# Three gated feed-forward chunks of a two-block transformer program as Strassen-Winograd products

## The chip, the cores and the metric

One core of a Trainium2 chip runs the whole program as one launch. The metric is device time in microseconds; three runs of the kernel before took 2245.39 to 2246.35 us, median 2246.18. In the profile PE is TensorE's matmuls and PEld its weight loads, DVE VectorE, ACT ScalarE, POOL GpSimd, SP the SyncE queue that issues the weights' DMAs.

## The reference

Two transformer blocks over 512 tokens of width 1024, in float32. The second block has two layers, each a mixer and a gated feed-forward net:

```python
def swiglu_ffn(x, w_gate_up, w_down):
    gu = x @ w_gate_up
    gate, up = gu[..., :FFN_HIDDEN], gu[..., FFN_HIDDEN:]
    return (jax.nn.silu(gate) * up) @ w_down

...
        x = layer_norm(DN_ALPHA * x + h, ln_g[i, 0], ln_b[i, 0])
        x = layer_norm(DN_ALPHA * x + swiglu_ffn(x, ffn_w_gate_up[i], ffn_w_down[i]), ln_g[i, 1], ln_b[i, 1])
```

`FFN_HIDDEN` is 2816, so `w_gate_up` is 1024 x 5632. All else of the program (a first block with two attentions, a recurrent mixer, a latent attention) is the same in both kernels.

## The kernel before, in words

Activations lie transposed in SBUF, features on the 128 partitions and 512 tokens along the free axis; `x` has `KD` = 8 such tiles. A float32 product is made of three float32r matmuls: each operand is split into a high half (rounded to float32r by a ScalarE copy) and a low half (the difference, by VectorE), and high x high, high x low and low x high are summed in one PSUM bank (L462 to L464).

A `Job` is one weight matrix cut into tiles of 128 output columns; the jobs of a stage run one after the other in `Gemm`. A hidden dimension of 22 tiles is worked in three chunks (`CHUNKS`, L3235) of 6, 8 and 8: `up00`, `down00`, `up01`, `down01`, `up02`, `down02` in layer 0, `up10` to `up12` in layer 1. An up job takes gate and up tiles alternately, so a chunk of 8 has 16 tiles, that is 8 pairs; a tile has 8 row blocks, 24 matmuls of 512 columns. Near a layer norm (`norms` of L3474) the last four tiles ahead and the first four behind run in halves of 256 tokens.

Each tile's weights are a `Part`: 1024 columns of float32 per partition (8 blocks of 128). SyncE's queue loads the parts in their order into three raw buffers (`Weights.load`, L225), each waiting until the low half of the part three before is made. `split_high` (L433, ScalarE) and `split_low` (L441, VectorE) turn a raw part into one of five slots of `w_hi` and `w_lo` (`SLOTS`); part g goes into the slot of part g - 5, so it is split as soon as that one's last matmul has ended (`freed_at_once`, behind the epilogue of that tile). TensorE waits for `lo` of a part at its first matmul (L459) and for the bank (L457). Plain jobs use six banks in turn, the norms the other two.

The epilogue of an up job is `SiluTimes` (L725): behind the gate tile ScalarE writes Silu(bank) to `tmp_r`; behind the up tile VectorE multiplies it with the bank into `tmp_y` (L754), ScalarE copies that to `hid_hi` (L744), VectorE makes `hid_lo` (L756). The down job's first tile waits for each of these row blocks (`hidden_ready`, L3400); its epilogue adds the bank to `x` (L693).

Every engine runs its own list in order; what else a stage does is hung in by hooks, called before or behind a numbered sub. GpSimd's list is the hooks' `gpsimd` one behind the other: sums and low halves for the norms (L1050 to L1063), later the rotary embedding. `Rope` makes its table on VectorE, one step behind each of 13 subs from `start_of(up00) + 9` on (L3491).

Of the kernel before, what the change touches and what calls it, by code (L numbers as in the profile page):

```python
# [8 lines left out]
F32 = mybir.dt.float32  # L9
# [46 lines left out]
class Core:  # L56


    def __init__(self, nc, ctx):
        self.nc, self.ctx, self.counters, self.stage_no = nc, ctx, {}, 0  # L60
# [7 lines left out]
    def ps(self, ctx, name, shape):  # L68
        return ctx.enter_context(self.nc.psum_tensor(f"{name}_{self.stage_no}", shape, F32))

# [127 lines left out]

class Part:


    def __init__(self, g, kt, tiles, pieces, width):
        self.g, self.kt, self.tiles, self.pieces, self.width, self.n = g, kt, tiles, pieces, width, kt * tiles * width
        assert self.n <= KD * P


class Weights:
# [4 lines left out]
    def __init__(self, core, ctx):  # L212
        self.parts, self.arrivals, self.issued = [], [0] * self.LOADS, 0
        self.raw = [core.sb(ctx, f"w32_{n}", [P, KD * P]) for n in range(self.LOADS)]
        self.landed = [core.sig(f"w_landed{n}") for n in range(self.LOADS)]
        self.hi, self.lo, self.used = core.sig("w_hi_ready"), core.sig("w_lo_ready"), core.sig("w_used")

    def add(self, kt, tiles, pieces, width=P):
        part = Part(len(self.parts), kt, tiles, pieces, width)
        self.arrivals[part.g % self.LOADS] += 16 * len(pieces)  # L220
        part.arrival = self.arrivals[part.g % self.LOADS]
        self.parts.append(part)
        return part

    def load(self, e, g):  # L225
        part, slot = self.parts[g], g % self.LOADS
        if g >= self.LOADS:
            e.wait_ge(*self.lo.at(g - self.LOADS + 1))
        for k0, kt, at, width, src in part.pieces:
            t, col = divmod(at, part.width)  # L230
            first = t * part.kt * part.width
            dst = self.raw[slot][:, first:first + part.kt * part.width].rearrange("p (k n) -> p k n", n=part.width)
# [3 lines left out]
            e.dma_start(dst, src).then_inc(self.landed[slot].sem, 16)  # L236

    def loads_before(self, e, g):
        g = min(g, len(self.parts))
        for n in range(self.issued, g):  # L240
            self.load(e, n)
        self.issued = max(self.issued, g)


class Job:
# [23 lines left out]
    def factors(self, g, s, k):  # L269

        (w_hi, w_lo), at = g.split_of(self.part(s.u)), (s.u % self.group * self.kt + k) * P
        hi, lo = (x[:, s.cols] for x in self.operand(s, k))
        return (w_hi[:, at:at + P], hi), (w_hi[:, at:at + P], lo), (w_lo[:, at:at + P], hi)

# [31 lines left out]
class Sub:  # L306


    def __init__(self, job, u, cols, group=1):
        self.job, self.u, self.cols, self.group = job, u, cols, group  # L310
        self.starts = [job.starts(u, k) if cols.start == 0 else None for k in range(job.kt)]
        self.ends = [job.ends(u, k) if cols.stop == T else None for k in range(job.kt)]


class Gemm:
# [5 lines left out]
    def __init__(self, core, ctx, jobs, norms=(), first_parts=9, slots=5, few_banks=None, bank=None, given=0, few_first=None,  # L321
# [15 lines left out]
        while n < len(tiles):  # L337
            behind = next((name for name in norms if starts[name] == n + EDGE), None)
            ahead = next((name for name in norms if starts[name] == n), None)
            if behind or ahead:  # L340
                self.edges[behind or ahead, "tail" if behind else "head"] = len(self.subs)
                for h in range(2):
                    for i in range(EDGE):
                        group = 1 if behind else (EDGE, 2)[h] if i == 0 else 0 if i < (EDGE, 2)[h] else 1
                        self.subs.append(Sub(*tiles[n + i], HALVES[h], group))
                n += EDGE
            else:
                j, u = tiles[n]
                together = j.together if isinstance(j, TokenJob) else 2 if (j, u) == (pair, 0) else 1
# [6 lines left out]
        for n, s in enumerate(self.subs):  # L356
            few = (few or s.job is few_banks) and not (s.job is pair and s.u == 2)
            b = n % (self.FEW if few else States.ROOM if s.job is few_first else self.BANKS)
            s.n, s.acc, s.before = n, self.bank[b][:, s.cols], before.get(b)
            before[b] = s  # L360
# [9 lines left out]
            if not s.ends[-1]:  # L370
# [32 lines left out]
    def finished(self, s):  # L403

        return self.weights.used.at(s.ends[-1].g + 1) if s.ends[-1] else self.partial.at(s.partial)
# [23 lines left out]

    def first_parts(self):  # L430
        return self.weights.parts[self.first + self.given:min(self.first + self.SLOTS, self.end)]

    def split_high(self, e, part):  # L433
        w = self.weights
        e.wait_ge(w.landed[part.g % w.LOADS].sem, part.arrival)
        if part.g >= self.first + self.SLOTS:
            e.wait_ge(*w.used.at(part.g - self.SLOTS + 1))
        e.activation(self.split_of(part)[0][:, 0:part.n], w.raw[part.g % w.LOADS][:, 0:part.n], ACT.Copy)\  # L438
         .then_inc(w.hi.sem, 1)

    def split_low(self, e, part):  # L441
        w = self.weights
        e.wait_ge(*w.hi.at(part.g + 1))
        w_hi, w_lo = self.split_of(part)
        e.tensor_tensor(w_lo[:, 0:part.n], w.raw[part.g % w.LOADS][:, 0:part.n], w_hi[:, 0:part.n].bitcast(F32),  # L445
                        ALU.subtract).then_inc(w.lo.sem, 1)

    def multiply(self, e, group, between):
# [3 lines left out]
        for k in range(kt):  # L452
            between(group[0].n + len(group) * k / kt, group[0].n + len(group) * (k + 1) / kt)
            for s in group:
                j, part = s.job, s.starts[k]
                if k == 0 and s.before:
                    e.wait_ge(*s.before.job.epilogue.emptied(self, s.before))  # L457
# [12 lines left out]
    def run(self, *hooks):  # L470
# [5 lines left out]
        def _(e):  # L476
            for hook in hooks:
                hook.sync_first(e)
            w.loads_before(e, self.end + w.LOADS)
# [11 lines left out]
        def _(e):  # L491
# [3 lines left out]
            for s in self.subs:  # L495
                if s.group:
# [4 lines left out]
        def _(e):  # L501
# [6 lines left out]
            for s in self.subs:  # L508
                for n in range(s.n, s.n + s.group):
# [6 lines left out]
                    for part in self.freed_in(n):  # L516
                        self.split_high(e, part)
                s.job.epilogue.scalar(e, self, s)
# [8 lines left out]
        def _(e):  # L527
# [6 lines left out]
            for s in self.subs:  # L534
                for n in range(s.n, s.n + s.group):
# [6 lines left out]
                    for part in self.freed_in(n):  # L542
                        self.split_low(e, part)
                s.job.epilogue.vector(e, self, s)
# [12 lines left out]
class Hook:  # L557
# [27 lines left out]
    def gpsimd(self, e):  # L585
        return

# [137 lines left out]
class SiluTimes(Epilogue):  # L725
# [9 lines left out]

    def scalar(self, e, g, s):
        i = s.u // 2
        if s.u % 2 == 0:
            e.wait_ge(*g.finished(s))
            g.dve_through(e, s.n - 3)  # L740
            e.activation(self.gate[:, i % 2, s.cols], s.acc, ACT.Silu).then_inc(g.act.sem, 1)  # L741
# [4 lines left out]
    def vector(self, e, g, s):  # L746
# [7 lines left out]
        e.tensor_tensor(y, self.gate[:, i % 2, s.cols], s.acc, ALU.mult).then_inc(g.made.sem, 1)  # L754
# [2403 lines left out]
def plan(core, A):  # L3158
# [43 lines left out]
    for layer, mixed in enumerate(("even_w_out_2", "mla_w_out_2")):  # L3202
# [7 lines left out]
        for c, (first, n) in enumerate(CHUNKS):  # L3210
            add(f"up{layer}{c}", 2 * n, KD,
                lambda u, first=first, up=up: columns(up, u % 2 * FFN2 + (first + u // 2) * P, KD)(0))
# [201 lines left out]
def even_out_to_end(core, ctx, A, o, out):  # L3414
# [63 lines left out]
    end.place(g, core.stat_bank, J["down11"], J["up12"], (J["last0"], J["last1"]), g.dve_of(g.last_sub(J["up10"], 11)))  # L3478
# [12 lines left out]
    rope = Rope(core, ctx, A, values_at, g.start_of(J["up00"]) + 9)  # L3491
# [26 lines left out]
    for quad in range(4):  # L3518
# [5 lines left out]
        else:  # L3524
# [3 lines left out]
    split.attention = mla  # L3528
    g.late = range(g.start_of(J["v1"]), g.start_of(J["mix1"]))
    g.run(states, RopeLoad(rope, states.dve.of("lo3")), ffn.first_norm, ffn.second_norm, kv_norm, RopeFirst(rope), q_norm, rope, mla,  # L3530
          odd.first_norm, end)
# [167 lines left out]
def second_block(core, A, o, out):  # L3699
    recurrence(core, o)  # L3700
    with ExitStack() as p:
        even_out_to_end(core, p, A, o, out)
# [3 lines left out]
def transformer_program(nc, A, out):  # L3706
    with ExitStack() as ctx:
# [7 lines left out]
        second_block(core, A, o, out)  # L3715
# [22 lines left out]
```

## Time and profile before

| | us |
|---|---|
| median of 3 runs | 2246.18 |
| profiled execution, its own time | 2248.02 |
| its span, first to last instruction | 2246.3 |
| PE busy, share of the span | 2184.9, 97% |
| DVE, ACT, POOL busy | 1036.7, 842.4, 243.5 |

The granted clock of TensorE was 0.992 of full speed over the span. Busy time of PE counts a matmul's latency, and matmuls overlap; how fast they follow each other is read from the starts in a timeline.

### The profile page before, as it was taken

The page shows a single profiled execution, that of the slowest core. Times are in us where ns is not written, and L with a number is a line of the kernel's source. Part 1 is how long each engine was busy: PE and PEld are TensorE (multiplying, and loading weights), DVE is VectorE, ACT ScalarE, POOL GpSimd, SP SyncE. Part 2 cuts the span into 40 slices and gives each one's busy share as a digit, 9 for nine tenths or more (in the row PEclk, how much of TensorE's full clock was granted, in tenths as well). Part 3 has the DMA queues.
Part 4 walks back from the last instruction along what each step waited for, and adds up shares of the span by engine and source line. Part 5 has one row for each costly group of instructions (what it writes and reads, how often), then busy time and mean ns, then how long its engine had stood idle before and what let it go on. Part 6 is the DMA issues. An engine that isn't in the chain of part 4 may idle for free.

```text
span 2246.3 us, 34926 instructions
## 1 busy us (share of the span) xinstructions
PE 2184.9 (97%) x14575; PEld 1791.7 (80%) x14575; DVE 1036.7 (46%) x1704; ACT 842.4 (38%) x1480; POOL 243.5 (11%) x327
## 2 busy tenths in 40 slices
PE   8999999999999999988999999999999999999998
PEld 7777778888888887867878888888976779888887
DVE  5243436454344345556547443333535555333335
ACT  5354444342232235234334323222446644222231
POOL 4000000000000011102314100000422214000000
PEclk9999999999999999989999999999999999999999
DMA  5312123233333323200013233333232212333321
GB/s 171 85 57 57 48 67 103 85 94 94 99 98 94 85 86 85 76 21 2 3 30 100 83 115 94 96 96 100 69 82 67 71 47 83 106 103 103 93 86 65
DMA packets 341336, 179.65 MB, mean 80 GB/s; under 512 B 44151, under 2 KB 332069, under 8 KB 341181
## 3 DMA queue, kind: packets, MB, share of 16 engines
q1 hardware_dynamic: 338860, 171.54, 27.2%
q0 software_dynamic: 2320, 5.89, 0.9%
q8 instruction: 116, 1.90, 0.3%
q14 instruction: 40, 0.32, 0.0%
HBM read 172.40 MB, written 2.11 MB: 78 GB/s over the span
## 4 chain that ended last, share of the span: by engine, by line
PE 45%; DVE 2%; POOL 1%; ACT 1%; issue 1%; DMA 0%; DVEq 0%; POOLq 0%; ACTq 0%
PE bank L462 13%; PE bank L464 13%; PE bank L463 13%; PE bank L1405 2%; PE bank L1431 1%; PE bank L1417 1%; POOL x L1063 0%; ACT w_hi L438 0%; PE bank L923 0%; PE bank L2933 0%; POOL act_lo L972 0%; PE bank L2941 0%; DVE w_lo L445 0%; DMA mla_swapped<-mla_qr 0%; DVE o L967 0%
## 5 line engine op out<-in xcount | busy, mean ns | idle before, releaser
L462 PE MATMUL bank<-act_hi,w_hi 128*128 128x512 f32 (+1 forms) x1960 | 737.0, 376 | 10.5 <-DVE w_lo L445 3.3
L464 PE MATMUL bank<-act_hi,w_lo 128*128 128x512 f32 (+1 forms) x1960 | 714.6, 365 | 0.0
L463 PE MATMUL bank<-act_lo,w_hi 128*128 128x512 f32 (+1 forms) x1960 | 714.4, 364 | 0.0
L445 DVE TENSOR_TENSOR w_lo<-w,w_hi 128x1024 fp32r<-128x1024 f32 (+2 forms) x327 | 400.2, 1225 | 404.5 <-ACT w_hi L438 404.3
L438 ACT ACTIVATE w_hi<-w 128x1024 fp32r<-128x1024 f32 (+1 forms) x328 | 336.6, 1028 | 342.2 <-PE bank L464 326.6
L462 PEld LDWEIGHTS bank<-act_hi,w_hi 128*128 128x128 f32 x1960 | 370.7, 189 | 84.2 <-issue 17.5
L464 PEld LDWEIGHTS bank<-act_hi,w_lo 128*128 128x128 f32 x1960 | 370.7, 189 | 60.1
L463 PEld LDWEIGHTS bank<-act_lo,w_hi 128*128 128x128 f32 x1960 | 371.4, 190 | 53.7 <-issue 1.0
L462 PE MATMUL bank<-hid_hi,w_hi 128*128 128x512 f32 (+1 forms) x672 | 249.5, 371 | 0.0
L463 PE MATMUL bank<-hid_lo,w_hi 128*128 128x512 f32 (+1 forms) x672 | 247.9, 369 | 0.0
L464 PE MATMUL bank<-hid_hi,w_lo 128*128 128x512 f32 (+1 forms) x672 | 247.8, 369 | 0.0
L693 DVE SCALAR_TENSOR_TENSOR x<-x,bank 128x512 f32<-128x512 f32 (+1 forms) x116 | 68.5, 592 | 228.0 <-PE bank L464 228.0
L462 PEld LDWEIGHTS bank<-hid_hi,w_hi 128*128 128x128 f32 x672 | 126.5, 188 | 22.7 <-issue 0.8
L464 PEld LDWEIGHTS bank<-hid_hi,w_lo 128*128 128x128 f32 x672 | 126.6, 188 | 21.3
L463 PEld LDWEIGHTS bank<-hid_lo,w_hi 128*128 128x128 f32 x672 | 126.6, 188 | 21.2
L1455 DVE TENSOR_REDUCE neg_max<-bank 128x1 f32<-128x128 f32 (+3 forms) x128 | 62.4, 488 | 115.5 <-PE bank L3289 42.3
L1487 ACT ACTIVATE probs_T<-bank 128x128 f32<-128x128 f32 (+3 forms) x128 | 55.9, 437 | 124.8 <-PE bank L1417 124.0
L744 ACT ACTIVATE hid_hi<-tmp_y 128x512 fp32r<-128x512 f32 (+1 forms) x48 | 28.6, 596 | 194.3 <-DVE tmp_y L754 194.3
L754 DVE TENSOR_TENSOR tmp_y<-tmp_r,bank 128x512 f32<-128x512 f32 (+1 forms) x48 | 30.8, 641 | 111.0 <-PE bank L464 108.2
L1494 ACT ACTIVATE probs<-bank,neg_max 128x128 f32<-128x128 f32 (+3 forms) x128 | 67.3, 526 | 24.3 <-DVE neg_max L1455 22.3
L741 ACT ACTIVATE tmp_r<-bank 128x512 f32<-128x512 f32 (+1 forms) x48 | 26.9, 561 | 131.9 <-PE bank L464 131.9
L972 POOL TENSOR_TENSOR act_lo<-x,act_hi 128x256 fp32r<-128x256 f32 x32 | 25.7, 804 | 355.8 <-ACT act_hi L1020 353.8
(440 smaller groups left out, 2352.4 us busy)
## 6 DMA issues: line engine op xcount, KB each, us to landing
w<-in_ffn_w_gate_up SPq DMA_DIRECT2D x88, 512.0 KB, 3.8
w<-in_w_in SPq DMA_DIRECT2D x41, 512.0 KB, 3.8
w<-in_w_up SPq DMA_DIRECT2D x32, 512.0 KB, 4.0
w<-in_w_down SPq DMA_DIRECT2D x32, 512.0 KB, 3.8
w<-in_ffn_w_down SPq DMA_DIRECT2D x32, 512.0 KB, 3.9
w<-in_even_w_in SPq DMA_DIRECT2D x28, 512.0 KB, 3.8
w<-in_ffn_w_down SPq DMA_DIRECT2D x16, 384.0 KB, 3.4
w<-in_w_out SPq DMA_DIRECT2D x8, 512.0 KB, 3.9
```

What stands on the lines that cost most here:

```text
L438: e.activation(self.split_of(part)[0][:, 0:part.n], w.raw[part.g % w.LOADS][:, 0:part.n], ACT.Copy)\
L445: e.tensor_tensor(w_lo[:, 0:part.n], w.raw[part.g % w.LOADS][:, 0:part.n], w_hi[:, 0:part.n].bitcast(F32), ALU.subtract).then_inc(w.lo.sem, 1)
L462: e.matmul(s.acc, *first, start=(k == 0), stop=False)
L463: e.matmul(s.acc, *second, start=False, stop=False)
L464: last = e.matmul(s.acc, *third, start=False, stop=(k == kt - 1))
L693: e.scalar_tensor_tensor(out=x, in0=x, scalar=self.alpha, in1=s.acc, op0=ALU.mult, op1=ALU.add)\
L744: e.activation(self.high(i)[:, s.cols], self.y[:, i % 2, s.cols], ACT.Copy).then_inc(g.act.sem, 1)
L754: e.tensor_tensor(y, self.gate[:, i % 2, s.cols], s.acc, ALU.mult).then_inc(g.made.sem, 1)
L1405: e.matmul(self.score[m % 2][:, 0:keys], self.queries(head)[:, P * i:P * i + P], self.keys(head)[:, 0:keys], start=True, stop=False)
L1455: e.tensor_reduce(self.neg_max[:, m % 4:m % 4 + 1], self.score[m % 2][:, 0:self.unit(m)[2]], AX.X, ALU.max, negate=True).then_inc(self.max ...
L1487: e.activation(self.probs_T[:, n % 3, 0:width], self.turned[n % 2][:, 0:width], ACT.Copy)\
L1494: e.activation(self.probs[:, m % self.RING, 0:keys], self.score[m % 2][:, 0:keys], ACT.Exp, bias=self.neg_max[:, m % 4:m % 4 + 1], accum_o ...
```

## The change

Chunks `up01`, `up02` and `up11` become `SevenJob`s. Gate tile and up tile of one pair are seen as a 2 x 2 matrix of blocks: a11, a12 are the gate's first and second four row blocks, a21, a22 the up tile's. The activations are 2 x 2 as well: b11, b12 the first four feature tiles for tokens 0 to 255 and 256 to 511, b21, b22 the last four. Seven block products (p1 to p7) with sums of blocks on either side give the four result blocks that eight products gave:

- the sums of activations T1 to T4 are made once per layer by GpSimd, and split by ScalarE and VectorE at four subs of the down job before;
- the sums of weights S1 to S4 are made by GpSimd for each pair;
- a pair's parts are a (a11, a12), b (S2, S1), c (S3, S4) and d (a22, 512 columns), split into the same five slots;
- ScalarE copies p1 from its bank (`kept`), VectorE adds the products up: the gate's two halves in `z` in SBUF, the up tile's two halves in place in PSUM, from which the multiplication reads them;
- a pair uses four banks, pairs alternate between two sets of four;
- a pair's two loads go to raw buffers 0 and 3 or 1 and 2; buffer 3 is new, in two pieces in freed SBUF (one is half of `tmp_r`, so these chunks have one gate buffer), and a load waits for the pair two before;
- the rotary table starts at `up00` + 5, and the end stage's rows are loaded behind `up11` and no longer behind `up10`.

```diff
+class PairPart(Part):
...
+        return {"a": [first], "b": [w.sums.at(4 * i + 2)], "c": [w.sums.at(4 * i + 4)], "d": [second]}[self.which]
...
+    def add_pair(self, kt, first, second):
+        rooms = self.pairs % 2, self.LOADS - self.pairs % 2
...
+        pair.loads[0].freed = [self.sums.at(4 * pair.i + 4), self.lo.at(pair.parts[0].g + 1)]
+        pair.loads[1].freed = [self.lo.at(pair.parts[3].g + 1)]
...
+            elif s.group:
+                four = [4 * (s.pair.i % 2) + i for i in range(4)]
...
+class SevenProducts(Hook):
...
+    def gpsimd(self, e):
...
+            for n in range(2):
+                e.tensor_tensor(self.y[:, n, :], core.AH[:, k + 4 * n, :].bitcast(F32), core.AL[:, k + 4 * n, :].bitcast(F32),
+                                ALU.add).then_inc(self.whole.sem, 1)
...
+            e.tensor_tensor(t1, b12, b11, ALU.subtract).then_inc(self.made.sem, 1)
+            e.tensor_tensor(t3, b22, b12, ALU.subtract).then_inc(self.made.sem, 1)
+            e.wait_ge(*self.made.at(4 * k + 1))
+            e.tensor_tensor(t2, b22, t1, ALU.subtract).then_inc(self.made.sem, 1)
+            e.wait_ge(*self.made.at(4 * k + 3))
+            e.tensor_tensor(t4, b21, t2, ALU.subtract).then_inc(self.made.sem, 1)
...
+            if before:
+                e.wait_ge(*w.sums.at(4 * i))
+                e.wait_ge(*w.lo.at(before.parts[1].g + 1))
+            else:
+                e.wait_ge(*self.made.at(16))
+            e.wait_ge(*w.landed_at(pair.loads[1]))
+            e.tensor_tensor(s1, a21, a22, ALU.add).then_inc(w.sums.sem, 1)
+            e.wait_ge(*w.landed_at(pair.loads[0]))
+            e.wait_ge(*w.sums.at(4 * i + 1))
+            e.tensor_tensor(s2, s1, a11, ALU.subtract).then_inc(w.sums.sem, 1)
+            if before:
+                e.wait_ge(*w.lo.at(before.parts[2].g + 1))
+            e.tensor_tensor(s3, a11, a21, ALU.subtract).then_inc(w.sums.sem, 1)
+            e.wait_ge(*w.sums.at(4 * i + 2))
+            e.tensor_tensor(s4, a12, s2, ALU.subtract).then_inc(w.sums.sem, 1)
...
+    def multiply(self, e, s, between):
...
+            for k in range(4):
+                high, low = x(k)
+                cols = slice(at * T + k * P, at * T + (k + 1) * P)
+                e.matmul(acc, w_hi[:, cols], high, start=k == 0, stop=False)
+                e.matmul(acc, w_hi[:, cols], low, start=False, stop=False)
+                last = e.matmul(acc, w_lo[:, cols], high, start=False, stop=k == 3)
...
+        if s is self.subs[0]:
+            e.wait_ge(*self.t_lo.at(4))
+        e.wait_ge(*w.lo.at(a.g + 1))
+        room(0)
+        product(p1, a, 0, plain(0, first)).then_inc(w.made.sem, 1)
+        room(1)
+        product(p2, a, 1, plain(1, first)).then_inc(w.used.sem, 1)
+        e.wait_ge(*w.lo.at(b.g + 1))
+        product(p6, b, 0, sums(1)).then_inc(w.made.sem, 1)
+        room(2)
+        product(p5, b, 1, sums(0)).then_inc(w.used.sem, 1)
+        e.wait_ge(*w.lo.at(c.g + 1))
+        product(p7, c, 0, sums(2)).then_inc(w.made.sem, 1)
+        e.wait_ge(*w.kept.at(i + 1))
+        product(p3, c, 1, plain(1, second)).then_inc(w.used.sem, 1)
+        e.wait_ge(*w.lo.at(d.g + 1))
+        room(3)
+        product(p4, d, 0, sums(3)).then_inc(w.used.sem, 1)
...
+    def scalar_pair(self, e, s):
...
+        e.wait_ge(*w.made.at(3 * i + 1))
+        if i:
+            e.wait_ge(*w.added.at(5 * i - 4))
+        e.activation(self.kept[:, :], self.halves(s.banks[0])[0], ACT.Copy).then_inc(w.kept.sem, 1)
+        for old in s.carried + s.pair.parts[0:1 if s.last else 2]:
+            for part in g.next_of(old):
+                g.split_high(e, part)
...
+    def vector_pair(self, e, s):
...
+        for old in s.carried[:1]:
+            for part in g.next_of(old):
+                g.split_low(e, part)
...
+        e.wait_ge(*w.made.at(3 * i + 2))
+        e.wait_ge(*w.kept.at(i + 1))
+        e.tensor_tensor(z[:, 0:3:2, :], p2_p6, spread(self.kept[:, :], 2), ALU.add).then_inc(w.added.sem, 1)
+        for old in s.carried[1:]:
+            for part in g.next_of(old):
+                g.split_low(e, part)
+        e.wait_ge(*w.made.at(3 * i + 3))
+        e.wait_ge(*w.added.at(5 * i + 1))
+        e.tensor_tensor(z[:, 3:5, :], p5_p7, spread(z[:, 2, :], 2), ALU.add).then_inc(w.added.sem, 1)
+        e.wait_ge(*w.added.at(5 * i + 2))
+        e.tensor_tensor(p5, p5, z[:, 4, :], ALU.add).then_inc(w.added.sem, 1)
+        e.wait_ge(*w.used.at(c.g + 1))
+        e.tensor_tensor(z[:, 1, :], p3, z[:, 3, :], ALU.add).then_inc(w.added.sem, 1)
+        for old in (a,) if s.last else (a, b):
+            for part in g.next_of(old):
+                g.split_low(e, part)
+        e.wait_ge(*w.used.at(d.g + 1))
+        e.tensor_tensor(p4, p4, z[:, 4, :], ALU.add).then_inc(w.added.sem, 1)
...
+            if layer == 0 and c or layer and c == 1:
+                jobs[f"up{layer}{c}"] = SevenJob(w, f"up{layer}{c}", 2 * n, KD, pieces)
...
-    rope = Rope(core, ctx, A, values_at, g.start_of(J["up00"]) + 9)
+    rope = Rope(core, ctx, A, values_at, g.start_of(J["up00"]) + 5)
+    splits = [g.start_of(J["down00"]) + 3 + k for k in range(4)]
```

`next_of(part)` is the part five further on, which takes the same slot; `carried` are parts c and d of the pair before. So in pair i ScalarE and VectorE split, in this order, d of pair i, a, b and c of pair i + 1, with the sums of products between them as the code shows. The epilogue of the pair (Silu, two multiplications of 256, copy, low half) comes behind `vector_pair` in VectorE's list.

## Rows read from the trace of the kernel before

**Rows 1.** The page, part 1: busy time of each engine, its share of the span, instructions.

```profile
PE 2184.9 (97%) x14575; PEld 1791.7 (80%) x14575; DVE 1036.7 (46%) x1704; ACT 842.4 (38%) x1480; POOL 243.5 (11%) x327
```

**Rows 2.** Windows over the first of the three chunks that change (the others alike).

```profile
core 0: us, PE busy (x) PEld busy (x) DVE busy (x) ACT busy (x) POOL busy (x), PEclk, DMA share, GB/s
1325.50:1412.50 87.00, 87.00 (x386) 72.03 (x385) 29.95 (x31) 24.49 (x31) 0.00 (x0) 1.00 0.34 100
```

**Rows 3.** Waits of PE from 1247 to 1600: us in total, times, longest.

```profile
PE bank L462 <- DVE act_lo L1080: 0.4, 1, 0.4
```

**Rows 4.** Timeline of PE, first matmul of up01 and of the job behind: start, duration.

```profile
1325.34 0.39 PE L462 MATMUL bank<-act_hi,w_hi 128*128 128x512 f32 x1
...
1412.38 0.39 PE L462 MATMUL bank<-hid_hi,w_hi 128*128 128x512 f32 x1
```

**Rows 5.** Timeline of PE, 256-column matmuls in up00: first and last of 33 distances.

```profile
1243.03 0.28 PE L462 MATMUL bank<-act_hi,w_hi 128*128 128x256 f32 x1
...
1246.99 0.28 PE L462 MATMUL bank<-act_hi,w_hi 128*128 128x256 f32 x1
```

**Rows 6.** Groups by line and form in that chunk, VectorE and ScalarE: weight splits.

```profile
L445 DVE TENSOR_TENSOR w_lo<-w,w_hi 128x1024 fp32r<-128x1024 f32 x16 | 19.6, 1226 | 31.1 <-ACT w_hi L438 31.1
...
L438 ACT ACTIVATE w_hi<-w 128x1024 fp32r<-128x1024 f32 x16 | 16.8, 1049 | 1.9 <-PE bank L464 1.9
```

**Rows 7.** Groups by form over the whole span: 256 columns out of PSUM.

```profile
L693 DVE SCALAR_TENSOR_TENSOR x<-x,bank 128x256 f32<-128x256 f32 x40 | 16.4, 412 | 43.3 <-PE bank L464 43.3
...
L741 ACT ACTIVATE tmp_r<-bank 128x256 f32<-128x256 f32 x8 | 3.0, 375 | 1.1 <-PE bank L464 1.1
```

**Rows 8.** Timeline of VectorE and ScalarE at the end of one pair of tiles: the epilogue.

```profile
1369.06 0.69 DVE L754 TENSOR_TENSOR tmp_y<-tmp_r,bank 128x512 f32<-128x512 f32 x1 [2.64 <-PE bank L464]
...
1369.78 0.63 ACT L744 ACTIVATE hid_hi<-tmp_y 128x512 fp32r<-128x512 f32 x1 [4.62 <-DVE tmp_y L754]
...
1370.44 0.69 DVE L756 TENSOR_TENSOR hid_lo<-tmp_y,hid_hi 128x512 fp32r<-128x512 f32 x1 [0.70 <-ACT hid_hi L744]
```

**Rows 9.** GpSimd by line: ns min/median/max, of 512 and of 256 columns.

```profile
L1050 POOL TENSOR_TENSOR norm_total<-norm_total,x x6: 1284/1290/1292, 1203.6 to 1844.8; 128x512 f32<-128x512 f32 x6
...
L1056 POOL TENSOR_TENSOR norm_total<-norm_total,x x18: 723/738/745, 1208.6 to 1866.9; 128x256 f32<-128x256 f32 x18
```

**Rows 10.** Timeline of VectorE and of GpSimd around 1192, before the feed-forward layer.

```profile
1191.85 5.69 DVE L445 TENSOR_TENSOR w_lo<-w,w_hi 128x1024 fp32r<-128x1024 f32 x3
...
1192.14 2.08 POOL L3133 TENSOR_TENSOR x<-x,early 128x512 f32<-128x512 f32 x1 [1.36 <-ACT early L620]
1194.86 1.60 POOL L3133 TENSOR_TENSOR x<-x,early 128x512 f32<-128x512 f32 x1 [0.64 <-ACT early L620]
```

**Rows 11.** Timeline of VectorE without GpSimd: starts of instructions that follow directly.

```profile
1197.97 1.23 DVE L445 TENSOR_TENSOR w_lo<-w,w_hi 128x1024 fp32r<-128x1024 f32 x1 [0.42 <-ACT w_hi L438]
1199.11 1.28 DVE L693 SCALAR_TENSOR_TENSOR x<-x,bank 128x512 f32<-128x512 f32 x2
...
1001.32 0.42 DVE L2655 TENSOR_TENSOR rw_M<-rw_bank,of_own_half 128x256 f32<-128x256 f32 x1 [0.83 <-PE rw_bank L2449]
1001.66 0.41 DVE L2656 TENSOR_TENSOR rw_TX<-rw_bank,of_own_half 128x256 f32<-128x256 f32 x1
```

**Rows 12.** Timeline of GpSimd and of VectorE at 1604, operands in SBUF and PSUM.

```profile
1604.62 0.94 POOL L1063 TENSOR_SCALAR x<-x,vec 128x256 f32<-128x256 f32 x1 [1.85 <-ACT act_hi L1074]
1605.63 0.90 POOL L972 TENSOR_TENSOR act_lo<-x,act_hi 128x256 fp32r<-128x256 f32 x1
...
1604.68 0.86 DVE L967 SCALAR_TENSOR_TENSOR x<-x,vec,bank 128x256 f32<-128x256 f32 x2
```

**Rows 13.** Timeline of VectorE in a late tile of job down00: idle time before each.

```profile
1321.46 0.69 DVE L693 SCALAR_TENSOR_TENSOR x<-x,bank 128x512 f32<-128x512 f32 x1 [1.57 <-PE bank L464]
1322.62 1.22 DVE L445 TENSOR_TENSOR w_lo<-w,w_hi 128x1024 fp32r<-128x1024 f32 x1 [0.47 <-ACT w_hi L438]
```

**Rows 14.** DMA issues of the same chunk: count, KB each, median us to landing.

```profile
w<-in_ffn_w_gate_up SPq DMA_DIRECT2D x9, 512.0 KB, 3.7
```

More of the change, by code:

```diff
@@ L235, in load, with loads_before @@
                 dst = dst.rearrange("p k (h n) -> p (k h) n", n=src.shape[-1])
[L236 to L242, printed above, removed]
+            e.dma_start(dst, src).then_inc(self.landed[load.room].sem, 16)
+    def loads_before(self, e, n):
+        n = min(n, len(self.loads))
+        for i in range(self.issued, n):
+            self.load(e, i)
+        self.issued = max(self.issued, n)
 class Job:
@@ L273, in factors, with __init__, bind_seven, starts @@
         return (w_hi[:, at:at + P], hi), (w_hi[:, at:at + P], lo), (w_lo[:, at:at + P], hi)
+class SevenJob(Job):
+    def __init__(self, weights, name, tiles, kt, pieces):
+        self.name, self.tiles, self.kt, self.group = name, tiles, kt, 1
+        self.pairs = [weights.add_pair(kt, pieces(u), pieces(u + 1)) for u in range(0, tiles, 2)]
+        self.parts = [part for pair in self.pairs for part in pair.parts]
+    def bind_seven(self, seven):
+        self.seven = seven
+        for pair in self.pairs:
+            pair.seven = seven
+    def starts(self, u, k):
+        return None
+    def ends(self, u, k):
+        return None
 class TokenJob(Job):
@@ L310, in __init__ @@
         self.job, self.u, self.cols, self.group = job, u, cols, group
+        self.pair = job.pairs[u // 2] if isinstance(job, SevenJob) else None
         self.starts = [job.starts(u, k) if cols.start == 0 else None for k in range(job.kt)]
@@ L359, in __init__ @@
             s.n, s.acc, s.before = n, self.bank[b][:, s.cols], before.get(b)
-            before[b] = s
+            if s.pair is None:
+                before[b] = lambda s=s: s.job.epilogue.emptied(self, s)
+            elif s.group:
+                four = [4 * (s.pair.i % 2) + i for i in range(4)]
+                s.banks, s.befores = [self.bank[b] for b in four], [before.get(b) for b in four]
+                for i, b in enumerate(four):
+                    before[b] = (lambda s=s, i=i: s.job.seven.emptied(s.pair.i, i)) if i < 2 else                         (lambda s=s: s.job.epilogue.emptied(self, self.subs[s.n + 1]))
             found[s.job, s.u, s.cols.start, s.cols.stop] = s
@@ L369, in __init__ @@
                         part.ended_in = leader.n + -(-leader.group * (k + 1) // s.job.kt) - 1
-            if not s.ends[-1]:
+            if s.pair and s.group:
+                s.last = n + 2 == len(self.subs) or self.subs[n + 2].pair is None
+                s.carried = self.subs[n - 1].pair.parts[2:] if self.subs[n - 1].pair else []
+                for k, part in enumerate(s.pair.parts):
+                    part.ended_by, part.ended_in = n + 1 if s.last and k else None, None
+            elif not s.pair and not s.ends[-1]:
                 partial += 1
@@ L428, in replaced, with next_of @@
         return [(p, parts[p.g - self.SLOTS]) for p in parts[self.first + max(self.SLOTS, self.given):self.end]]
+    def next_of(self, part):
+        g = part.g + self.SLOTS
+        return [self.weights.parts[g]] if self.first + self.given <= g < self.end else []
     def first_parts(self):
@@ L495, in _ @@
             for s in self.subs:
-                if s.group:
+                if s.pair and s.group:
+                    s.job.seven.multiply(e, s, between)
+                elif s.group:
                     self.multiply(e, self.subs[s.n:s.n + s.group], between)
@@ L517, in _ @@
                         self.split_high(e, part)
+                if s.pair and s.group:
+                    s.job.seven.scalar_pair(e, s)
                 s.job.epilogue.scalar(e, self, s)
@@ L543, in _ @@
                         self.split_low(e, part)
+                if s.pair and s.group:
+                    s.job.seven.vector_pair(e, s)
                 s.job.epilogue.vector(e, self, s)
@@ L753, in vector @@
         g.dve_through(e, s.n - 4)
-        e.tensor_tensor(y, self.gate[:, i % 2, s.cols], s.acc, ALU.mult).then_inc(g.made.sem, 1)
+        if s.pair:
+            for cols, acc in zip(HALVES, s.halves):
+                last = e.tensor_tensor(self.y[:, i % 2, cols], self.gate[:, 0, cols], acc, ALU.mult)
+            last.then_inc(g.made.sem, 1)
+        else:
+            e.tensor_tensor(y, self.gate_of(s), s.acc, ALU.mult).then_inc(g.made.sem, 1)
         e.wait_ge(*g.act_of(s))
```

236 lines of the change are left out of this document (200 added, 36 removed).

## The prediction

> **What bounds the kernel now.** I read the page first: TensorE is busy for 97% of the span [rows 1]. A mean over many stages decides nothing, so next come the three stretches that the change rewrites, cut out by windows: in each, TensorE is busy for the whole 87.00 us at a granted clock of 1.00 (2.4 GHz), VectorE for about 30 us, ScalarE for 24 us, GpSimd for none [rows 2]. The list of TensorE's waits over the first feed-forward layer has one entry, of 0.4 us [rows 3]; the three stretches have none. So these chunks cost what TensorE's stream costs. The first matmul of chunk up01 starts at 1325.34 and the first behind it at 1412.38 [rows 4]: 87.04 us for 8 pairs of 48 matmuls, 226.7 ns each, 10.88 us a pair. The 0.39 us that a matmul's own row shows is its latency; they overlap, so I use the distance between starts.
>
> **TensorE's part.** The change replaces 48 matmuls of 512 columns by 84 of 256 (7 products, 4 row blocks, 3 terms). Half the columns would save an eighth if a half matmul cost half. The trace has such matmuls at the edges of the norms, each with a weight load of its own like the new ones: 33 lie between 1243.03 and 1246.99 [rows 5], 120.0 ns each, not 113.3. So a pair takes 84 x 0.120 = 10.08 us, 0.80 less; a chunk 80.64 us, 6.40 less; three chunks 19.2 us less, if nothing makes TensorE wait.
>
> **What the pairs now ask of the others.** Durations per pair:
> - VectorE: four low halves of weights, three of 1,024 at 1.23 us and one of 512 at 0.69 (before: two of 1,024); the two wide sums out of PSUM at 0.69; three sums and two multiplications of 256 at about 0.41; the low half of the result at 0.69 [rows 6 to 8]. In all 8.5 us of 10.08, against 3.8 of 10.88 before. Two of the small sums write into PSUM, which no VectorE instruction of this kernel does: not under the 0.41 of a row that reads PSUM, not much over the 0.69 of a 512 row; I take 0.41, as the size is the same.
> - ScalarE: 3 x 1.05 + 0.63 for the high halves, 0.38 for the copy of p1, two of about 0.63: 5.2 us [rows 6 to 8]. Not a bound.
> - GpSimd: four sums of 512 columns at 1.29 us [rows 9], 5.2 us.
>
> No engine is full alone. But VectorE's weight splits and its last low half read two tensors from SBUF, and so do GpSimd's sums. At 1192 the trace shows such a meeting: three w_lo in a row with two GpSimd adds take 5.69 us [rows 10]. Alone they would start 1.14 us apart (1197.97 to 1199.11 [rows 11]) and end after 3.51 us. So each add delays VectorE by (5.69 - 3.51) / 2 = 1.09 us of its own 1.29: the two take turns, and only the ends overlap. An instruction with one operand in PSUM isn't touched: two of L967 keep 0.47 us each beside a GpSimd instruction [rows 12].
>
> **The loop that this closes.** GpSimd's sums for the next pair wait until VectorE has split the present ones (S1, S2 behind b's low half, S3, S4 behind c's), and VectorE goes on with that low half c, the result's low half, d and the next a, which all meet them. In order of the queues, with the distances of rows 11 for VectorE: b and c 1.14 each; S1 handed over 1.09; S2 directly behind it 1.29 + 0.07 = 1.36, the gap that GpSimd leaves between two of its own [rows 12] (VectorE's p4 sum, its multiplications and the 0.70 us wait for ScalarE's copy [rows 8] go by under S1 and S2); result's low half 0.60; S3 1.09; d 0.60; S4 1.09; a 1.14; then the wide sum, 0.69 and 0.04 until its result is seen, and two small sums at 0.33 each [rows 11]. Together 10.64 us, more than TensorE's 10.08. So the loop is late by 0.56 us more with each pair. It starts with a lead: in a pair paced by TensorE p3 ends at 6/7 of 10.08 and about 0.2 later is seen, z1 is done at 9.25, and a's low half, 1.47 earlier in the loop, at 7.8, 2.3 us before the next pair needs it. Seven rounds of 0.56 make 3.9; less 2.3, TensorE loses 1.6 us a chunk, from the sixth pair on, at the first product of each pair, waiting for w_lo. 6.40 - 1.6 = 4.8 us a chunk, 14.4 us in three.
>
> **The rest of the edit.**
> - The T sums: GpSimd, 8 of 512 and 16 of 256, 8 x 1.29 + 16 x 0.74 = 22 us [rows 9] per layer, in the 12-tile chunk ahead, where GpSimd has nothing behind the norm. Their splits, 4 x 1.05 on ScalarE and 4 x 1.23 on VectorE, fall into the last tiles of the down job, where VectorE is idle for 1.57 + 0.47 us a tile [rows 13]. The last of them gates the first pair, behind S sums that meet it at the port: 0 to 0.6 us in each of two layers; I take 0.3, 0.6 in all.
> - Loads: SyncE's queue now waits for split and S sums of the pair two before. A load needs 3.7 us [rows 14]. The up tile of pair i+2 is released by d of pair i; the sums that need it start about 4.8 us later (S4, a, the three sums, b). Cost 0, with 1.1 us of cover; without it the loop grows by what is late.
> - The copy of p1 and the eight banks: the copy is 0.38 us on ScalarE [rows 7] and has four products of cover; a bank returns after two pairs. Cost 0. The gate's single buffer waits for the low half before it, done long before Silu. Cost 0.
> - At the end of a chunk the down job needs the last low half in its eighth row block, about 4.8 us after the start, and has it after some 4. Cost 0; TensorE would wait the difference.
> - The rotary table starts four subs earlier: the same steps on VectorE, which has room. Cost 0; at most four steps of 512 at 0.69, if they delayed the norm's end. The end's rows are loaded a chunk later and read behind the last job. Cost 0, with a chunk and two jobs as cover.
>
> Sum: -19.2 + 4.8 + 0.6 = -13.8 us. The profiled execution took 2248.0 us (1.7 outside its span), so 2234.2; the median of the runs shown, 2246.2, lies 1.8 lower, hence 2232.4, rounded up for the bounds at zero that I took on the low side: **2233 us**.
>
> **Rivals.**
> 1. The port never holds TensorE: the loop stays under 10.08, because GpSimd fits into the stretches in which VectorE works out of PSUM or waits. For it: those are 4 us a pair. Against it: GpSimd's waits put its sums where VectorE splits. Then -19.2: 2227.
> 2. The loop is longer but under the break-even: PSUM writes at 0.69 on its path, later wake-ups, adds of 1.60 us as one at 1194.86 [rows 10], or loads that land late. At 11.0 us a chunk loses 7 x 0.92 - 2.3 = 4.1, three gain 7: 2239; at the break-even nothing.
> 3. **Slower**: no overlap at the handover. VectorE's five at 1.23 or 0.69 (5.07), GpSimd's four at 1.29 (5.16) and the three sums at 0.69 and 0.41 (1.51) then stand end to end: 11.74 us. A chunk loses 7 x 1.66 - 2.3 = 9.3, more than the 6.4 it gains: 8.7 us over three, 0.6 at the starts, 2255. The point from which this decides is (6.4 + 2.3) / 7 + 10.08 = 11.32 us a pair. The rows at 1192 speak against it: each add cost 1.09, not 1.29. The Trainium skill states it more strictly, on the page "SBUF — State Buffer", section "SBUF: two separate sides": a VectorE instruction with two SBUF inputs and a GpSimd instruction that reads SBUF lock each other out for the whole instruction. That the two exclude each other the trace confirms; that it costs the whole 1.29 it doesn't.
> 4. The change doesn't save what it says: matmuls of 256 columns at 129.5 ns instead of 120.0 (10.88 / 84), and nothing is gained: 2246. The rows show 120.0 over tile borders with waits that were met, so only new stops at the seven borders could do it.
>
> **How the numbers follow.** About 0.2% (4.5 us) is what a measurement of this kernel can tell from no change. Chances: my forecast (2229 to 2238) 0.50, rival 1 0.17, rival 2 0.18, rival 3 0.10, rival 4 0.05. Faster than 2241.7: the first two and half of rival 2, 0.76. Same: the other half and most of rival 4, 0.13. Slower: rival 3 and a rest, 0.11. The range runs from rival 1's 2227, less a microsecond, to the break-even at 2245, and leaves out rival 3 and the rest.
>
> **What would show it.** In the new profile: matmuls of 128x256 in the three chunks 120 ns apart; the chunks at some 82.2 us instead of 87.04; in the first five pairs no wait of TensorE, in the last three waits of half a microsecond at p1 for w_lo; w_lo and GpSimd's sums with two durations each, alone (1.23, 1.29) and behind the other (up to about 2.3); VectorE busy for over 80% of these chunks. Wrong: waits of TensorE at other places (S sums through ScalarE's high halves, the copy of p1, a landing), waits from the second pair on, or w_lo that keeps its 1.23 everywhere.

## The result, and the profile after

The changed kernel takes 2243.61 us (median of 13 runs, 2240.51 to 2245.69) against 2246.35 of the kernel before (13 runs, 2244.46 to 2251.93, run beside it): ratio 0.9983, 95% interval 0.9975 to 0.999. By the medians that is 2.7 us or 0.12% less, by the ratio 3.8 us (2.2 to 5.6): a gain under the 0.2% that the prediction called distinguishable, though the interval leaves out 1, where 13.8 us were forecast. 2243.61 lies inside the range, 10.6 us above the predicted 2233.

The three chunks are not where the difference lies. The page's first part, the busy times of the changed kernel, answers to [rows 1]:

```profile
span 2243.5 us, 37307 instructions
...
PE 2172.0 (97%) x15439; PEld 1819.7 (81%) x15439; DVE 1207.5 (54%) x1904; ACT 896.3 (40%) x1560; POOL 463.4 (21%) x471
```

VectorE and GpSimd took on 171 and 220 us of work, TensorE's share is what it was. Next the timeline of PE at chunk up01, which answers to [rows 4]: the last matmul ahead of it, its first one, the first of its sixth and of its seventh pair, and the first behind it. Columns: start, duration, engine, line, out<-in, and in brackets the idle time before and what ended it.

```profile
1326.78 0.39 PE L599 MATMUL bank<-hid_hi,w_lo 128*128 128x512 f32 x1
1327.30 0.39 PE L824 MATMUL bank<-act_hi,w_hi 128*128 128x256 f32 x1
...
1378.21 0.39 PE L824 MATMUL bank<-act_hi,w_hi 128*128 128x256 f32 x1 [0.50 <-DVE w_lo L580]
...
1388.95 0.39 PE L824 MATMUL bank<-act_hi,w_hi 128*128 128x256 f32 x1 [0.50 <-DVE w_lo L580]
...
1409.76 0.40 PE L597 MATMUL bank<-hid_hi,w_hi 128*128 128x512 f32 x1
```

The chunk lasts 1409.76 - 1327.30 = 82.46 us, where 82.2 was forecast and 87.04 stood before. The pairs that wait are 1388.95 - 1378.21 = 10.74 us apart (forecast 10.64). The wait in front of the chunk is the 0.52 of the first two rows less 0.22 of the matmul, 0.30 us (forecast 0.3). The other two chunks take 82.40 and 82.31 us by the same reading. Against 87.04 each, three chunks gain 4.58 + 4.64 + 4.73 = 13.95 us.

The turns that the two engines take show in the groups by form of VectorE and GpSimd in up01 (line, engine, operation, tiles, shapes, count | busy us, mean ns | idle time before):

```profile
L580 DVE TENSOR_TENSOR w_lo<-seven_s,w_hi 128x1024 fp32r<-128x1024 f32 x14 | 16.4, 1216 | 0.0
L580 DVE TENSOR_TENSOR w_lo<-w,w_hi 128x1024 fp32r<-128x1024 f32 x9 | 13.9, 1549 | 0.5 <-ACT w_hi L572 0.5
L1104 DVE TENSOR_TENSOR hid_lo<-tmp_y,hid_hi 128x512 fp32r<-128x512 f32 x7 | 8.5, 1220 | 4.9 <-ACT hid_hi L1087 4.9
...
L907 DVE TENSOR_TENSOR bank<-bank,seven_z 128x256 f32<-128x256 f32 x8 | 3.5, 432 | 0.3
```

```profile
L801 POOL TENSOR_TENSOR seven_s<-w,seven_s 128x512 f32<-128x512 f32 x6 | 10.5, 1744 | 0.0
L796 POOL TENSOR_TENSOR seven_s<-seven_s,w 128x512 f32<-128x512 f32 x6 | 7.8, 1293 | 0.9
L793 POOL TENSOR_TENSOR seven_s<-w 128x512 f32<-128x512 f32 x3 | 6.5, 2155 | 11.2 <-DVE w_lo L580 11.2
```

S2 (L796), behind S1, keeps the 1.29 us of a sum alone; S1 (L793) and S4 (L801) are recorded longer, 2.16 and 1.74; both come while VectorE splits weights or its result, with two tensors read. On VectorE the result's low half takes 1.22 instead of 0.69 [rows 8], a's w_lo 1.55 instead of 1.23 [rows 6], and d's, of 512 columns, 1.78 instead of 0.69 in every pair but the last, behind which GpSimd has no more sums; b's and c's keep 1.22. The sums into PSUM (L907) take 0.43. VectorE is busy for 71.8 of 82.5 us, 87%.

The list of TensorE's waits from 1240 to 1600 (us in total, times, longest) shows an entry that [rows 3] has no like of:

```profile
PE bank L597 <- issue: 3.0, 1, 3.0
PE bank L824 <- DVE w_lo L580: 3.0, 6, 0.5
PE bank L597 <- DVE act_lo L1428: 0.4, 1, 0.4
PE bank L597 <- POOL act_lo L1320: 0.2, 1, 0.2
```

The six waits of half a microsecond in two chunks are the forecast ones. "Issue" means that no awaited signal is shown for the 3.0 us. The timeline places it at the end of up02, between its last matmul and the first ones of job down02:

```profile
1535.60 0.28 PE L826 MATMUL bank<-seven_t_hi,w_lo 128*128 128x256 f32 x1
1538.91 0.77 PE L597 MATMUL bank<-hid_hi,w_hi 128*128 128x512 f32 x1 [3.04 <-issue]
1539.48 0.63 PE L598 MATMUL bank<-hid_lo,w_hi 128*128 128x512 f32 x1
1539.91 0.63 PE L599 MATMUL bank<-hid_hi,w_lo 128*128 128x512 f32 x1
1540.33 0.63 PE L597 MATMUL bank<-hid_hi,w_hi 128*128 128x512 f32 x1
```

What the first down tile lacked is seen on the other engines: timelines of VectorE, ScalarE and SyncE's queue in those 7 us, put together here in order of time.

```profile
1531.86 0.69 DVE L580 TENSOR_TENSOR w_lo<-w,w_hi 128x512 fp32r<-128x512 f32 x1
...
1532.58 6.63 SPq L328 DMA_DIRECT2D w<-in_ffn_w_down  x4
...
1536.50 1.06 ACT L572 ACTIVATE w_hi<-w 128x1024 fp32r<-128x1024 f32 x1 [4.67 <-DMA w<-in_ffn_w_down]
...
1537.59 1.23 DVE L580 TENSOR_TENSOR w_lo<-w,w_hi 128x1024 fp32r<-128x1024 f32 x1 [4.44 <-ACT w_hi L572]
```

Read it downwards: VectorE makes the last pair's d (the 512-column w_lo) until 1532.55; that frees raw buffer 2, and SyncE issues a down load at 1532.58; ScalarE can split it at 1536.50, VectorE at 1537.59, and TensorE goes on when that ends, some 0.1 us later. TensorE needed it at 1535.72.

The stop has a tail. The down job's first matmuls start 427 ns apart instead of 227. The windows of the stop and of what follows, at the end of up02 and of up11, show the granted clock; the columns are in the first line:

```profile
core 0: us, PE busy (x) PEld busy (x) DVE busy (x) ACT busy (x) POOL busy (x), PEclk, DMA share, GB/s
1535.60:1538.90 3.30, 0.28 (x3) 0.09 (x2) 1.31 (x2) 1.65 (x2) 0.00 (x0) 0.89 1.18 299
1538.90:1544.60 5.70, 5.69 (x14) 4.46 (x14) 4.68 (x9) 3.20 (x5) 0.00 (x0) 0.50 0.72 200
2052.75:2056.10 3.35, 0.28 (x3) 0.10 (x2) 1.32 (x2) 1.66 (x2) 0.00 (x0) 1.00 1.15 297
2056.10:2060.20 4.10, 4.10 (x12) 3.19 (x13) 3.48 (x7) 1.60 (x3) 0.00 (x0) 0.61 0.56 163
```

At 0.50 TensorE runs at 1.2 GHz of its two levels, for 5.7 us behind the first stop (14 matmuls, 0.2 us more each and a little at the edge: 2.9) and for most of 4.1 us behind the second (by the starts 1.7). The two stops themselves are 3.31 - 0.12 and 3.35 - 0.12, 6.4 us. In all 11.0 us. So 13.95 less the 0.30 in front of up01 and less 11.0 leaves 2.65 us, where the two profiled spans differ by 2.8 (2246.3 and 2243.5). Chunk up01 has no such stop. A plain load takes the buffer given by the count of plain loads so far modulo three; counted in the code, 177 lie ahead of down01, whose first load so takes buffer 0, freed long before, and 185 ahead of down02: buffer 2.

The Trainium skill, page "TensorE: Matmul & The Clock Gate", Part 1, states that a 512-column matmul takes 426.7 ns start to start at the lower level; the rows above (1539.48 to 1539.91 to 1540.33) agree with 0.42 to 0.43.

### The profile page after: what moved, and what is told of

It is laid out like the page before. It is cut to its first block and busy times, and to the rows that moved or that the text cites. A ratio compares the mean times of both kernels' runs of the same rounds, so it can differ in the third digit from the quotient of the medians.

```text
span 2243.5 us, 37307 instructions
## 1 busy us (share of the span) xinstructions
PE 2172.0 (97%) x15439; PEld 1819.7 (81%) x15439; DVE 1207.5 (54%) x1904; ACT 896.3 (40%) x1560; POOL 463.4 (21%) x471
## 5 line engine op out<-in xcount | busy, mean ns | idle before, releaser
L597 PE MATMUL bank<-act_hi,w_hi 128*128 128x512 f32 (+1 forms) x1576 | 586.6, 372 | 10.5 <-DVE w_lo L580 3.3
L599 PE MATMUL bank<-act_hi,w_lo 128*128 128x512 f32 (+1 forms) x1576 | 564.6, 358 | 0.0
L598 PE MATMUL bank<-act_lo,w_hi 128*128 128x512 f32 (+1 forms) x1576 | 564.4, 358 | 0.0
L572 ACT ACTIVATE w_hi<-w 128x1024 fp32r<-128x1024 f32 (+2 forms) x316 | 317.4, 1011 | 313.7 <-PE bank L599 273.0
L597 PEld LDWEIGHTS bank<-act_hi,w_hi 128*128 128x128 f32 x1576 | 298.3, 189 | 69.0 <-issue 17.5
L599 PEld LDWEIGHTS bank<-act_hi,w_lo 128*128 128x128 f32 x1576 | 298.2, 189 | 45.0
L598 PEld LDWEIGHTS bank<-act_lo,w_hi 128*128 128x128 f32 x1576 | 298.7, 190 | 38.7 <-issue 1.0
L824 PE MATMUL bank<-seven_t_hi,w_hi 128*128 128x256 f32 x384 | 108.1, 282 | 0.0
L825 PE MATMUL bank<-seven_t_lo,w_hi 128*128 128x256 f32 x384 | 107.9, 281 | 0.0
L826 PE MATMUL bank<-seven_t_hi,w_lo 128*128 128x256 f32 x384 | 107.6, 280 | 0.0
```

What stands on the lines that cost most here:

```text
L572: last = e.activation(self.split_of(part)[0][:, at], src, ACT.Copy)
L597: e.matmul(s.acc, *first, start=(k == 0), stop=False)
L598: e.matmul(s.acc, *second, start=False, stop=False)
L599: last = e.matmul(s.acc, *third, start=False, stop=(k == kt - 1))
L824: e.matmul(acc, w_hi[:, cols], high, start=k == 0, stop=False)
L825: e.matmul(acc, w_hi[:, cols], low, start=False, stop=False)
```

## The experiments

The theory: (A) the missing gain went into late landings of the first down load, because the loads' rotation puts it into the buffer that the chunk's last low half frees; (P) the 0.5 us waits inside the chunks come from VectorE and GpSimd taking turns, and from where b's low half stands in VectorE's list. Each run was timed beside the kernel before on the same chip; the ratio is to that.

**The down job begins with buffer 0.** One line behind the pairs of a `SevenJob`, which sets the count of plain loads to the next multiple of three:

```diff
         self.parts = [part for pair in self.pairs for part in pair.parts]
+        weights.singles = -(-weights.singles // weights.LOADS) * weights.LOADS
```

> The changed kernel with one edit: the count that picks the raw buffer of a plain load is rounded up to a multiple of three behind each of the three chunks, so that the first weights of the down job go into buffer 0 (free since the last pair but one) and not into buffer 2 (free only when d of the last pair is split). Theory A (the late landing in buffer 2 stopped TensorE for 3.3 us at the end of up02 and of up11, and the half clock behind it is its consequence): both stops and both stretches at 427 ns a matmul go, 3.1 + 2.8 and 3.1 + 1.9 us, so about 2232.7 against 2243.6, ratio to before about 0.994. Theory B (the stop has another cause: the last low half of the hidden tile, or TensorE's own queue, as the profile names no releaser): the stops stay, 2243.6, ratio 0.998.

Measured: 2234.91 us, ratio 0.9942 (0.9929 to 0.9956). Waits of PE from 1240 to 1600 in this kernel:

```profile
PE bank L825 <- DVE w_lo L581: 3.0, 6, 0.5
PE bank L598 <- DVE act_lo L1429: 0.4, 1, 0.4
PE bank L598 <- POOL act_lo L1321: 0.2, 1, 0.2
```

The stop by "issue" is gone and the half-microsecond waits are untouched. Windows of up01, up02 and the stretch behind it:

```profile
1324.00:1406.50 82.50, 80.96 (x673) 80.15 (x674) 71.81 (x91) 37.69 (x53) 41.14 (x24) 1.00 0.30 87
1450.00:1532.40 82.40, 80.89 (x674) 80.05 (x673) 71.87 (x91) 37.68 (x53) 39.75 (x24) 1.00 0.29 84
1532.40:1538.10 5.70, 5.70 (x27) 4.69 (x26) 4.71 (x7) 3.15 (x4) 0.00 (x0) 1.00 0.64 186
```

With no stop the clock stays at 1.00: 27 matmuls lie in 5.7 us where 14 did. Of 2246.35 the ratio takes off 13.0 us, beside 13.8 forecast. Against the changed kernel it is 0.9942 for 0.9983, 9.2 us, where its trace showed 11.0.

**The down job begins with buffer 2 behind all three chunks.** The same place, the opposite edit:

```diff
+        weights.singles += (2 - weights.singles) % weights.LOADS
```

> The changed kernel with the same count moved to 2 modulo 3 behind each chunk, so that the first down weights of all three chunks go into the late buffer 2, that of up01 too, which had none of the stop. Theory A: a third stop of about 3.1 us with a stretch at half clock of 2 to 3 us at the end of up01: 2248 to 2249.5, ratio to before about 1.001. Theory B: nothing at the end of up01, 2243.6.

Measured: 2247.91 us, ratio 0.9998 (0.999 to 1.0007). Waits of PE from 1240 to 1600, and the timeline at the end of up01, where the changed kernel has no stop:

```profile
PE bank L598 <- issue: 6.2, 2, 3.2
```

```profile
1409.34 0.28 PE L827 MATMUL bank<-seven_t_hi,w_lo 128*128 128x256 f32 x1
1412.80 0.76 PE L598 MATMUL bank<-hid_hi,w_hi 128*128 128x512 f32 x1 [3.18 <-issue]
1413.36 0.63 PE L599 MATMUL bank<-hid_lo,w_hi 128*128 128x512 f32 x1
```

A third stop came where the buffer says it should, with its own stretch of 5.2 us at 0.50. Three stops eat the whole gain; the ratio is a little under the 1.001 expected. Against the run before, three stops cost (0.9998 - 0.9942) x 2246 = 12.6 us, 4.2 each; by the trace a stop and its tail are 5 to 6 us. The two intervals allow 7.6 to 17.5 us for the three, so the times alone don't fix the price of a stop.

**b's low half ahead of the wide sum**, on top of the first edit. VectorE splits b before it waits for p5 and p7, so GpSimd's S1 and S2 start earlier in the pair:

```diff
+        for part in g.next_of(a):
+            g.split_low(e, part)
         e.wait_ge(*w.made.at(3 * i + 3))
...
-        for old in (a,) if s.last else (a, b):
+        for old in () if s.last else (b,):
```

> The first experiment (buffer 0) and besides b's low half moved ahead of the wide sum of p5 and p7 in VectorE's list, so that GpSimd's S1 runs while VectorE sums out of PSUM. Theory P (the turns that VectorE and GpSimd take at SBUF make the loop of 10.7 us a pair): with S1 beside the three sums the loop falls to about 9.8 us, under the 10.08 of TensorE, the half microsecond waits at p1 go in all three chunks: 4.5 us less than the first experiment, about 2228. Theory Q (the loop is VectorE's own list and its waits for ScalarE, whatever GpSimd does): the sum of the list is the same, the waits at p1 stay, 2232.7.

Measured: 2227.54 us, ratio 0.9909 (0.9896 to 0.9923), the best version here that computes all. In its waits from 1240 to 1600 the six became one:

```profile
PE bank L825 <- DVE w_lo L581: 0.4, 1, 0.4
```

The chunks are 80.22 and 80.49 us long; the next run shows 79.78 for a chunk without any wait, so 0.4 to 0.7 us are left. The windows of up01 and up02 show GpSimd's sums in less time, 36.9 us for 24 against 41.1 and 39.8, as they meet VectorE less:

```profile
1326.20:1406.50 80.30, 80.19 (x673) 79.98 (x674) 70.18 (x90) 37.33 (x52) 36.88 (x24) 1.00 0.31 90
1450.00:1530.50 80.50, 80.06 (x673) 79.82 (x673) 70.64 (x89) 37.38 (x52) 36.83 (x24) 1.00 0.30 86
```

**S sums over half the columns**, on top of the first edit. GpSimd's sums work on 256 of 512 columns from the second pair on; half of each S sum is left out, so the output is not the reference's.

```diff
+            if before:
+                s2, s1, s3, s4, a11, a12, a21, a22 = (x[:, 0:T // 2] for x in (s2, s1, s3, s4, a11, a12, a21, a22))
```

> The first experiment (buffer 0), with GpSimd's four sums of weights made over 256 of their 512 columns from the second pair of each kind on: half of the S sums is left out, the splits and products work on stale columns there. Theory P: each sum takes some 0.74 us and holds VectorE up for 0.55 less, the loop falls by about 2.2 us to some 8.5, no wait at p1: 2227 to 2228. Theory Q: the waits at p1 stay, 2232.

Measured: 2227.74 us, ratio 0.9907 (0.9893 to 0.992). No wait for w_lo is left at all, and the window of up01 has GpSimd at 25.13 us:

```profile
1325.80:1405.60 79.80, 79.80 (x674) 79.80 (x673) 65.18 (x91) 38.30 (x53) 25.13 (x24) 1.00 0.33 95
```

Up01 runs from 1325.78 to 1405.56, 79.78 us. VectorE's 91 instructions are the same in number and size, and are busy for 65.18 us instead of 71.81. So the waits inside the chunks come from GpSimd's sums; how much of that is VectorE held off for less time and how much the sums being ready sooner, this run doesn't divide.

**The order alone.** The reordering without the edit of the buffers.

> The changed kernel with b's low half moved ahead of the wide sum z34, and the buffers of the down loads left as in the changed kernel. If the two losses are independent (theory): the three chunks shorten by about 2 us each as in the run with both edits (up01 80.2, up02 80.5 us), the two stops of 3.0 to 3.3 us stay as long as they are, because d's low half of the last pair moves with TensorE's end (it ends 3.9 us before it in the runs with and without the reorder), and the time is about 2237 us, ratio to before 0.995 (0.994 to 0.9965). Rival (VectorE's stream ends at its own pace, whatever TensorE does): d's low half comes no earlier, TensorE arrives 2 us sooner and stands 5 us at two ends instead of 3; then only the chunk without a stop gains, about 2241 us, ratio 0.9975.

Measured: 2235.8 us, ratio 0.9953 (0.9939 to 0.9967). Waits of PE from 1240 to 1600 and the timeline at the end of up02:

```profile
PE bank L597 <- issue: 2.9, 1, 2.9
PE bank L824 <- DVE w_lo L580: 0.5, 1, 0.5
```

```profile
1530.42 0.64 PE L597 MATMUL bank<-hid_hi,w_hi 128*128 128x512 f32 x1 [2.93 <-issue]
1530.86 0.63 PE L598 MATMUL bank<-hid_lo,w_hi 128*128 128x512 f32 x1
1531.29 0.63 PE L599 MATMUL bank<-hid_hi,w_lo 128*128 128x512 f32 x1
```

TensorE arrives earlier and stands as long as before, 2.9 and 3.1 us (at the end of up11): the last d moves with it. The rival's 5 us are not there. The two losses add up: 0.9983 - 0.9953 is 6.7 us for the order (7.4 on top of the first edit), 0.9953 - 0.9909 is 9.9 us for two stops (9.2 without the order).

**The down job begins with buffer 1**, so that its second load takes buffer 2.

```diff
+        weights.singles += (1 - weights.singles) % weights.LOADS
```

> The changed kernel with the count set so that the first down load behind each chunk takes raw buffer 1, and the second takes buffer 2, the one that d's low half of the last pair frees. Theory (only the first tile of the down job has no cover): buffer 1 is freed with a's low half of the last pair, some 10 us before the end; the load into buffer 2 is issued 3.1 us before TensorE's end and ready 6.3 us later, that is 3.2 us after the end, and is needed only one down tile (24 matmuls of 0.227, 5.4 us) after it. No stop and no half clock, about as the run with buffer 0 first: ratio 0.994 (0.993 to 0.9955), no wait by issue among TensorE's waits. Rival (any load behind buffer 2 stops TensorE, because the queue is then full and the splits are late): stops of 1 to 3 us at the second tile of the down jobs, ratio 0.996 to 0.999.

Measured: 2237.09 us, ratio 0.9955 (0.9942 to 0.9967), at the edge of the expected band. No wait by issue, no matmul at half clock; but a wait appeared that neither theory had. Waits of PE from 1240 to 1600:

```profile
PE bank L825 <- DVE w_lo L581: 3.0, 6, 0.5
PE bank L598 <- DVE hid_lo L1105: 1.7, 2, 0.9
```

VectorE's timeline at the end of up01 (TensorE enters the down job at 1407.87) shows whence it comes:

```profile
1407.41 0.41 DVE L910 TENSOR_TENSOR seven_z<-bank,seven_z 128x256 f32<-128x256 f32 x1
1409.88 1.23 DVE L581 TENSOR_TENSOR w_lo<-w,w_hi 128x1024 fp32r<-128x1024 f32 x1 [2.06 <-ACT w_hi L573]
1411.02 0.42 DVE L915 TENSOR_TENSOR bank<-bank,seven_z 128x256 f32<-128x256 f32 x1
1411.48 0.75 DVE L1100 TENSOR_TENSOR tmp_y<-tmp_r,bank 128x256 f32<-128x256 f32 x2
1412.93 0.69 DVE L1105 TENSOR_TENSOR hid_lo<-tmp_y,hid_hi 128x512 fp32r<-128x512 f32 x1 [0.70 <-ACT hid_hi L1088]
```

The split of the second down part stands in VectorE's list ahead of the sum for p4. TensorE itself could have waited for it another two microseconds; VectorE, in its order, stood 2.06 us for it, and the last low half of the result came at 1413.62 instead of 3.6 us behind the chunk's end. The eighth row block was due at 1407.87 + 4.81 = 1412.68. So about 0.9 us are lost at each of three ends, 2.6 in all. A fourth wait stands at the start of up11, in the waits of PE from 1940 to 2110:

```profile
PE bank L825 <- DVE seven_t_lo L926: 0.9, 1, 0.9
```

It is the wait for the T sums' last low half. GpSimd's first S sums of up11 begin 11.9 us before the chunk here and 20.8 us before it in the run with buffer 0; that the changed count delays that chunk's first loads would explain it, but no run isolates it. By the times this run is (0.9955 - 0.9942) x 2246 = 2.9 us slower than the one with buffer 0, with intervals that overlap.

## Why the prediction was right or wrong

- **TensorE's part: right.** Inside the chunks the new matmuls start 120 ns apart (1535.48 to 1535.60 in the changed kernel's timeline); without waits (the run with half of the sums) up01 takes 79.78 us, 118.7 ns a matmul, where 80.64 was forecast. Rival 4, no saving, did not come.
- **The loop through VectorE and GpSimd: right in its mechanism, too small in its price.** 10.74 us for 10.64, waits of half a microsecond at the first product of the last three pairs, gone with half the GpSimd work, and but for single waits of 0.4 to 0.5 with another order. The loss in up01 was 2.7 us (82.46 - 79.78) for 1.6; that the chunk still came out at 82.46 for 82.2 is partly luck, as TensorE's own part was 0.9 shorter than forecast. ScalarE's terms add up to 5.4 us a pair and not to the 5.2 written there; 37.69 us for eight pairs were measured, so nothing hangs on it. Rival 1, that this never holds TensorE, fell; so did rival 3: by its whole-length handovers the pairs would be 11.74 us apart. The Trainium skill, page "SBUF — State Buffer", section "SBUF: two separate sides", says that whichever of such a pair starts first has the shared port for its whole instruction. That the engines hold each other off these runs confirm; summed end to end as in rival 3 it comes out 1.0 us a pair too long.
- **Sums that write PSUM at 0.41: right**, 0.43 us. **The start of a layer at 0.3: right** in layer 0, where p1 starts 0.30 late, just behind the last low half of the T sums; in layer 1 up11 starts without a wait. The bound of 0.6 did not hold in the last experiment, with 0.9. In none of the other "Cost 0" steps of the edit (the copy of p1, the banks, the rotary table, the end's rows) did a wait of TensorE appear in the changed kernel; together with those above they leave the 13.0 us of the first experiment for 13.8 forecast.
- **"Loads: ... Cost 0, with 1.1 us of cover": wrong, and this is the step that failed.** It followed only the loads that the pairs themselves need. The load behind the chunk goes through the same queue and the same buffers, and behind two of the three chunks the rotation gives it buffer 2, whose last user is the up tile of the last pair, released by the last d. Most rows for the sum were at hand; when d is done is read from the changed kernel, 3.2 us before TensorE needs the tile (1532.55 to 1535.72). Landing 3.7 [rows 14], high half 1.05 and low half 1.23 [rows 6] make 6.0; so 2.8 us late, and 3.2 were measured. Where the buffer falls follows from counting plain loads modulo three in the code; the prediction did not count. A wait of TensorE for a landing stood among its own signs of being wrong, and that sign came.
- **The tail was in no term.** Behind each stop the matmuls ran at half clock for 4 to 6 us, which took another 1.7 to 2.9 us. The prediction priced a stop at its length.
- **"At the end of a chunk ... Cost 0"** held in the changed kernel (the last low half is made 3.6 us behind the end for 4.8 of need), but with 1.2 us of cover only: one late weight ahead of it in VectorE's list used that up in the last experiment.

Rival 2 named "loads that land late", but as a longer loop inside the chunk; the late load was at the chunk's edge, in front of another job. So by the trace four fifths of the forecast gain, 11.0 us of 13.8, went into one wait that was not counted, at two places; by the runs without it 9.2 and 9.9 us.

## What to carry to other kernels

When a stage changes who frees a buffer, follow the rotation to the first loads of the next stage too, and price each by issue, landing and both splits against the time at which TensorE gets there. A tile that lands late can cost twice, in the engine that needs it and in an in-order list where its split stands ahead of other work; where a count decides which buffer comes first, shift the count. Two engines that shut each other out can be parted by order: one split (b's low half) put earlier in VectorE's list gave back 6.7 us here.

## What the runs showed of the hardware

- After stops of 3.2 to 3.3 us TensorE's granted clock was at its lower level, 1.2 GHz: 0.50 over 5.7 us and over 5.2 us, 0.61 as a mean over 4.1 us. Behind the stop at up02 it had fallen within the stop (0.89 there); behind the one at up11, with 1.00 in the stop, the first three matmuls still started 0.23 to 0.31 us apart, and only those from 2057.19 on 0.43. Behind the waits of 0.84 to 0.93 us in the last experiment it stayed at 1.00.
- A wait that the list of waits calls "issue" was a late weight tile: its cause was found in the timelines of the other engines, not in that list.
